# Four channel-wise norms of a two-layer encoder step: the last hand-over of two channel tiles becomes two hand-overs of one

### What does this kernel compute?

```python
def _layer(x, c, shift_prev, s_rwkv, s_ret, pos, p):
    mod = jax.nn.silu(c) @ p['ada_w'] + p['ada_b']
    sh1, sc1, gt1, sh2, sc2, gt2 = [u[:, None, :] for u in jnp.split(mod, 6, axis=-1)]
    h = (_rms_norm(x, p['norm_pre'][0]) * (1.0 + sc1) + sh1).astype(x.dtype)
    mix, new_shift, new_rwkv, new_ret = _token_mixer(h, shift_prev, s_rwkv, s_ret, pos, p)
    x = (x + gt1 * _rms_norm(mix, p['norm_post'][0])).astype(x.dtype)
    h = (_rms_norm(x, p['norm_pre'][1]) * (1.0 + sc2) + sh2).astype(x.dtype)
    f = jnp.square(jax.nn.relu(h @ p['w_ffn_up'])) @ p['w_ffn_down']
    x = (x + gt2 * _rms_norm(f, p['norm_post'][1])).astype(x.dtype)
```

### Which lines change?

The last entry of `HP`, channel tiles 6 and 7, is made two entries of one tile each, so there are six hand-overs instead of five behind each of the four norms. Marks and waits follow the length of `HP`.

```diff
-HP = ((0,), (1,), (2, 3), (4, 5), (6, 7))
+HP = ((0,), (1,), (2, 3), (4, 5), (6,), (7,))
...
     out = []
-    for j in range(6):
-        out += [f"hx{tag}.{j}"] * (j < 5) + [f"h{tag}.{j - 1}"] * (j > 0)
+    for j in range(len(HP) + 1):
+        out += [f"hx{tag}.{j}"] * (j < len(HP)) + [f"h{tag}.{j - 1}"] * (j > 0)
     return out
...
-                wait_mark(po, "ve", l, "h0.4")
+                wait_mark(po, "ve", l, f"h0.{len(HP) - 1}")
...
-                gemm(l, "lora", [((l, f"h0.{j}"), HP[j]) for j in range(5)])
+                gemm(l, "lora", [((l, f"h0.{j}"), HP[j]) for j in range(len(HP))])
...
-                    gemm(l, f"up{f}", [((l, f"h1.{j}"), HP[j]) for j in range(5)] if f == 0 else ())
+                    gemm(l, f"up{f}", [((l, f"h1.{j}"), HP[j]) for j in range(len(HP))] if f == 0 else ())
...
-                wait_mark(ac, "ve", l, "h0.4")
+                wait_mark(ac, "ve", l, f"h0.{len(HP) - 1}")
...
-                wait_mark(ac, "ve", l, "h1.4")
+                wait_mark(ac, "ve", l, f"h1.{len(HP) - 1}")
...
-                for j in range(6):
-                    if j < 5:
+                for j in range(len(HP) + 1):
+                    if j < len(HP):
                         t_ = HP[j]
```

More of the change, by code:

```diff
@@ L255, in marks_ac @@
 def marks_ac():
-    return count_marks(lambda l: (["silu", "ct"] + [f"x{b}" for b in range(NBLK)] + ["sq0.3", "par", "sd0", "mod"] if l == 0 else five("sq0") + ["sd0"]) + five("hi0") + ["mod3"] * (l > 0) + ["lora"],
-                       lambda l: ["nsh", "mh0", "mh1", "mh2", "mh3"] + [f"sqm.{i}" for i in range(5)] + ["modg"] * (l == 0) + [f"sqm.{i}" for i in range(5, KD)] + ["sdm"] + five("sq1") + ["mod1"] * (l == 0) + ["sd1"] + five("hi1") + ["mod2"] * (l == 0) + ["next"] * (l < DEPTH - 1) + eight("sqf") + ["sdf"] + ["modn"] * (l < DEPTH - 1) + four("o") * (l == DEPTH - 1))
+    return count_marks(lambda l: (["silu", "ct"] + [f"x{b}" for b in range(NBLK)] + ["sq0.3", "par", "sd0", "mod"] if l == 0 else five("sq0") + ["sd0"]) + [f"hi0.{j}" for j in range(len(HP))] + ["mod3"] * (l > 0) + ["lora"],
+                       lambda l: ["nsh", "mh0", "mh1", "mh2", "mh3"] + [f"sqm.{i}" for i in range(5)] + ["modg"] * (l == 0) + [f"sqm.{i}" for i in range(5, KD)] + ["sdm"] + five("sq1") + ["mod1"] * (l == 0) + ["sd1"] + [f"hi1.{j}" for j in range(len(HP))] + ["mod2"] * (l == 0) + ["next"] * (l < DEPTH - 1) + eight("sqf") + ["sdf"] + ["modn"] * (l < DEPTH - 1) + four("o") * (l == DEPTH - 1))
 def build(nc, io, outs, scratch):
```

### What does the profiler show before the change?

The page is one execution under the profiler, slowest core; times in us unless marked ns, Lnnn a source line. Parts: engine busy times, 40 slices in busy tenths (PEclk is TensorE's granted clock), DMA queues, the critical chain, the costliest instruction groups (busy, mean ns, idle before and its releaser), DMA issues.

```text
span 4154.0 us, 84441 instructions
## 1 busy us (share of the span) xinstructions
PE 3954.9 (95%) x36004; PEld 3499.8 (84%) x36004; DVE 2012.4 (48%) x3239; ACT 1419.4 (34%) x2345; POOL 288.7 (7%) x463
## 2 busy tenths in 40 slices
PE   7999999999999998999989999999999999989998
PEld 6888888888876687999978888888888666989997
DVE  4544554553445554333365455545443455554344
ACT  4343344343322323222243333444433223232222
POOL 1000000000111021000000000000001110100000
PEclk9999999999999999999999999999999999999998
DMA  6222222222456473443332222222224565412222
GB/s 206 66 62 70 70 74 63 66 71 74 141 199 214 158 243 114 125 129 109 116 110 66 63 66 74 70 63 68 70 78 137 196 204 167 155 47 75 71 72 71
DMA packets 476464, 446.09 MB, mean 107 GB/s; under 512 B 18766, under 2 KB 408968, under 8 KB 475216
## 3 DMA queue, kind: packets, MB, share of 16 engines
q1 hardware_dynamic: 417136, 251.74, 20.0%
q0 software_dynamic: 41568, 155.70, 11.5%
q10 hardware_dynamic: 17408, 33.56, 2.2%
HBM read 344.48 MB, written 96.45 MB: 106 GB/s over the span
## 4 chain that ended last, share of the span: by engine, by line
PE 85%; DVE 8%; ACT 3%; issue 2%; DMA 2%; DVEq 0%; ACTq 0%; POOL 0%; SPq 0%
PE ps L803 83%; DVE scr L2063 4%; PE ps L807 3%; ACT scr L1497 1%; DVE w_lo L2076 1%; DMA scr<-in_ada_w_dram 1%; DVE h_lo L2063 1%; DVE lw L2063 1%; ACT w_hi L1510 0%; DVE acc L2063 0%; ACT L1497 0%; ACT scr L1650 0%; DMA scr<-in_x_sample_dram 0%; DMA w_raw<-in_w_ffn_down_dram 0%; DMA scr<-in_state_ret_dram 0%
## 5 line engine op out<-in xcount | busy, mean ns | idle before, releaser
L803 PE MATMUL ps<-h_hi,w_hi 128*128 128x320 f32 x4544 | 1102.6, 324 | 77.7 <-DVEq L2071 26.0
L803 PE MATMUL ps<-h_lo,w_hi 128*128 128x320 f32 x4544 | 1040.5, 310 | 0.0
L803 PE MATMUL ps<-h_hi,w_lo 128*128 128x320 f32 x4544 | 1039.2, 310 | 0.0
L803 PEld LDWEIGHTS ps<-h_hi,w_hi 128*128 128x128 f32 x4544 | 747.0, 189 | 165.8 <-issue 135.3
L803 PEld LDWEIGHTS ps<-h_lo,w_hi 128*128 128x128 f32 x4544 | 765.5, 189 | 0.0
L803 PEld LDWEIGHTS ps<-h_hi,w_lo 128*128 128x128 f32 x4544 | 764.4, 189 | 0.0
L803 PE MATMUL ps<-scr 64*64 64x64 f32 (+10 forms) x13248 | 682.7, 250 | 22.0 <-DVEq L2227 11.7
L803 PEld LDWEIGHTS ps<-scr 64*64 64x64 f32 (+4 forms) x13248 | 465.3, 141 | 220.6 <-issue 166.1
L1510 ACT ACTIVATE w_hi<-w_raw 128x1024 fp32r<-128x1024 f32 (+1 forms) x468 | 410.8, 878 | 701.7 <-PE ps L803 687.9
L2076 DVE TENSOR_TENSOR w_lo<-w_raw,w_hi 128x1024 fp32r<-128x1024 f32 (+1 forms) x468 | 469.5, 1003 | 264.9 <-ACT w_hi L1510 243.7
L1497 ACT ACTIVATE scr<-ps 128x256 f32<-128x256 f32 (+7 forms) x899 | 377.2, 420 | 591.4 <-PE ps L803 391.3
(11 more groups left out here) (155 smaller groups left out, 3006.8 us busy)
## 6 DMA issues: line engine op xcount, KB each, us to landing
w_raw<-in_w_in_dram SPq DMA_DIRECT2D x180, 512.0 KB, 3.7
scr<-in_ada_w_dram POOLq DMA_DIRECT2D x40, 1024.0 KB, 6.1
scratch_z<-scr SPq DMA_DIRECT2D x124, 320.0 KB, 2.2
scr<-in_state_ret_dram POOLq DMA_DIRECT2D x64, 512.0 KB, 4.6
out_dram<-scr ACTq DMA_DIRECT2D x64, 512.0 KB, 3.1
w_raw<-in_w_ffn_up_dram SPq DMA_DIRECT2D x64, 512.0 KB, 4.0
w_raw<-in_w_ffn_down_dram SPq DMA_DIRECT2D x128, 256.0 KB, 2.6
scr<-scratch_z POOLq DMA_DIRECT2D x24, 1280.0 KB, 9.3
```

The costliest lines, as they stand in the source:

```text
L803: return pe.matmul(out, lhsT, rhs, start=start, stop=stop, skip_group_check=True)
```

### What were the times without the change?

| | before |
|---|---|
| median of 3 runs | 4152.17 us (4150.52 to 4161.12) |
| profiled execution | 4155.82 us, span 4154.0 us |
| granted TensorE clock, mean | 0.982 |
| TensorE busy | 3954.9 us (95%) |
| VectorE busy | 2012.4 us (48%) |
| ScalarE busy | 1419.4 us (34%) |
| chain that ended last | TensorE 85%, VectorE 8%, ScalarE 3% |
| TensorE waits for a VectorE mark (`L2071`), matmuls of `L803` | 28.1 us, 9 times |

### What was expected?

The prediction took TensorE, in turns with the engines that feed it, to bound the stage. It summed 3 x 0.5 + 0.9 = 2.4 us slower, 4154.6 us in all, range 4149 to 4160.

### Did it help?

New time over old: 1.0026, so close to no change.

The kernel with the change took 4164.65 us (median of 9 runs, 4157.48 to 4170.27) against 4152.38 us for the kernel before (9 runs, 4146.87 to 4161.12). The ratio is 1.0026, with a 95% interval of 1.0015 to 1.0037: 6 to 15 us slower, where 2.4 us had been forecast. A second series gave 1.0033 (1.0021 to 1.0045). The medians lie about 12 us apart in both.

A forecast was written before the change was run, and what follows sets the result against it.

The forecast's parts named there:

- The last hand-over was not on the path: Norm before layer 1's MLP: TensorE, busy with tiles 4 and 5 until 3676.3, never waits for low parts ready at 3675.64.
- The gain of 0.4 us: At each of three norms: low parts of tiles 4 and 5 come about 0.8 us earlier, saving TensorE's 0.4 us wait.
- the loss of 0.9 us: At each of three norms: output tile 0 ends after 7 of 8 steps instead of 6, one step of 0.91 us.
- +0.5 forecast: Net for each of three norms: +0.9 us for the later step less 0.4 us of saved wait.
- the forecast step of 0.9: First norm of layer 0: TensorE streams from tile 2 to the end, so nothing is gained and 0.9 us is lost.
- the 2.4 us of the sum: Whole kernel: 3 x 0.5 us for three norms plus 0.9 us for the first norm of layer 0.
- The clock taken as fixed: All four norms: the sum counted later starts and gained waits only, with no term for TensorE's clock.
- the rival: Three norms: longer idle time halves TensorE's clock, late weights shift MLP transfers; some 5 us each, 4167 us; slower: chance 0.05.

### Why was the prediction too low?

The main cause of the measured outcome is TensorE's granted clock. The change made the kernel about 12 us slower (4164.65 against 4152.38 us in one series, 4163.73 against 4151.62 in another; ratios 1.0026 and 1.0033). The mean clock of its runs fell from 0.982 to 0.980. In the second series (1 - clock) x span is 83.3 us against 72.8, at most 10.5 us more; in the runs of the kernel before, 0.001 of clock went with only 2.4 us, and by that the fall is worth about 6 us. Behind each norm TensorE sits idle between the second and the third output tile of the first product (output tiles 1 and 2). With unread matmuls in that idle time, and nothing else altered, the changed kernel took 4155.56 us instead of 4163.73, at a mean clock of 0.9826 instead of 0.9800. So filling that idle time gives the clock back, and two thirds of the added time with it.

**The last hand-over was not on the path: right.** The argument was that TensorE never waited for channel tiles 6 and 7, so dividing them could not start their matmuls earlier in a way that counts. The traces bear it out: behind layer 1's MLP norm the only wait that went is the one for tiles 4 and 5.

**The gain of 0.4 us and the loss of 0.9 us for each of three norms: right.** The gain was to come from VectorE scaling one tile fewer ahead of the low parts of 4 and 5, which start 0.81 us earlier where 0.8 had been forecast; the loss from the interleaving, in which output tile 0 ends a step later, and with it the eviction and the weights of output tile 2. Measured from the first matmul on channel tile 2 to output tile 2, the three later norms take 0.49, 0.49 and 0.47 us more, against +0.5 forecast. The parts were seen apart: TensorE's order changed alone gave +0.87 to +0.89, and from there the one-by-one hand-over took 0.38 to 0.41 back. (In TensorE's old order the hand-over alone gives only 0.24 to 0.26, since TensorE then needs tiles 6 and 7 at once and waits a little for 7.) In the first norm the idle time ahead of output tile 2 went from 1.33 to 2.21 us, the forecast step of 0.9. These are readings of the trace. Over whole runs the 2.4 us of the sum are less sure. In the second series the means differ by 12.8 us (4164.6 and 4151.8), and that less 10.5 us of clock leaves 2.3 us; but 10.5 is the most that the clock can be given. With the idle time filled, and the clock that of the kernel before, the changed kernel was still 3.9 us slower than it in one series and 5.0 in another.

**The clock taken as fixed: this step failed.** The sum counted microseconds of later starts at an unchanged rate and left the clock to the rival: that "the three later starts of output tile 2 lengthen the idle time in which TensorE's clock falls to half", some 5 us at each of three norms, 4167 us, inside a chance of 0.05 for slower. What the runs showed in its place is a mean clock of 0.9802 and 0.9800 instead of 0.982, worth some 6 to 10 us, where the sum had nothing. The outcome, 4164.65 us, lies near that rival's time, and that is luck in part. Its mechanism held in kind, not in detail: nothing shows late transfers behind the norms (from the start of the third output tile the DMA engines moved 158, 82, 166 and 77 GB/s, against 158, 82, 164 and 77 before), and the traces show at most 1.7 us for each slow stretch there, not 5. The trace before carried the warning, a clock of 0.53 right behind the 2.07 us of idle time in layer 1's MLP.

In ten traces (of the kernel before, the kernel after and the variants between them), the 3.4 us from the start of output tile 2 held a slow stretch in 0 of 8 places where the idle time ahead was filled down to 0.46 us, in 0 of 7 where it was 1.33, and in 17 of 25 where it was 2.06 to 2.96. Before the change the two products of the token mixer had 1.33 us there, after it 2.2. The MLP's had 2.07 and have 2.95. So the change moved mainly the mixer's products into the group with slow stretches: 3 of 4 in the two traces after, 0 of 4 in the two before. The MLP's had them already: 3 of 4 before, 2 of 4 after. In all that is 3 of 8 places before and 5 of 8 after, one stretch more per execution, which is at most 1.7 us.

**What stays open.** Those stretches explain only a small part. By (1 - clock) x span the traces after lost 78.8 and 75.3 us, those before 75.4 and 71.9, a difference of 3.4 us, while all runs together differ by about 9 to 10.5; the traced executions after were among its faster ones, and where the other runs lose their clock was not seen. Nor do single traces show the gain from filling: the two traces of the filled kernel, without a slow stretch at any of the four places, lost 72.9 and 76.8 us. By the same formula, changing TensorE's order alone cost 5.8 us of clock (4157.3 us) and the one-by-one hand-over alone 5.4 (4157.44 us), though the hand-over alone leaves the idle time ahead of output tile 2 as it was. And when only the weights of output tile 2 were made late, with idle times of 2.06 and 2.80 us, the loss grew by 1.9 us only. That filling this idle time gives the clock back is shown; where most of the loss lies, why each variant loses as much as it does, and what the same filling would give the kernel before, is not.

### What carries over to other kernels?

Where two output tiles share a stream of parts, a finer last part makes the first of them end later: look at what hangs on each tile's end, not only at what the parts wait for. A change that lengthens idle times of TensorE, here from 1.3 to 2.2 us and from 2.1 to 2.9, can cost more in clock than in waiting. So read the granted clock behind such idle times in the trace before, and give the clock a term of its own in the sum. One trace is one draw: compare the mean clock over all runs of both kernels before explaining a difference of 0.3%.

### What did the runs show of the hardware?

The kernel before, unchanged, ran with mean clocks between 0.980 and 0.984. In the first series the kernel after went from 4157.5 us at 0.982 to 4170.3 at 0.979, so its time follows the clock: (1 - clock) x span differs by 12.7 us between these two runs, the times by 12.8. The Trainium skill ("TensorE: Matmul & The Clock Gate", Part 1: The HAM clock gate) says that how many matmuls run at the low clock varies between runs of the same kernel with the moment at which the kernel starts. The two traces of the kernel before agree that it varies, with 0.77 and 0.54 between 30 and 60 us; that the moment of the start decides it, no run here shows.

Seventeen matmuls of 128 x 320 that nobody reads, in the idle time of each MLP's first product, took 2.66 us on an engine that would have waited, delayed output tile 2 by nothing (13.78 us from the first matmul on channel tile 2, as without them), and together with the twelve in the idle time of each of the token mixer's products made the kernel 8.2 us faster than without them.
